# Hybrid attention and SSD block: parameter loads on the sync queue, squares behind rounding, transposes two rounds ahead, identity products at the start

### Which function is being tuned?

```python
h = rms_norm(x, norm_mix_g)
u = h @ w_in                      # 2048 x 12352: q | k | v | z | x,B,C | dt
A = dilated_window_attention(...) # 16 heads of 128, three dilations
B = ssd_mixer(...)                # conv, SiLU, chunked scan in two directions, gated norm
x = x + concat(A, B) @ w_out      # 4096 x 2048
x = x + relu(rms_norm(x, norm_mlp_g) @ w_up) ** 2 @ w_down   # 2048 x 8192, 8192 x 2048
```

### What was edited?

Ten small loads (conv, gain and bias rows) are issued by the sync queue behind the fourth slot of pieces, no longer by ScalarE at its start. On ScalarE and VectorE the squares of a piece come behind its rounding and behind the rounding of the chunk. Before the first chunk TensorE transposes two pieces of x in place of three, and makes sixteen products of the identity with itself between them and four behind; after that each round of transposes stands two rounds ahead of its chunk in place of three. The transposes of the parameter rows move from chunk 2 to chunk 4. The sites of the bias product (behind chunk 5) and of `dt_unit` (behind chunk 6) stay.

```diff
@@ sync
                         load(3 * w + r, j, [in_cols(j, COL_X + 256 * g, 256), in_cols(j, COL_B + 128 * g, 128),
                                             in_cols(j, COL_C + 128 * g, 128)])
+                        if m is None and s == 3:
+                            sp.dma_start(rowsA[:, :], conv_w[0, 0:4, :].rearrange("k (t p) -> (k t) p", p=P)).then_inc(rows_in, 16)
+                            sp.dma_start(rowsB[0:32, :], conv_w[0, 4, :].rearrange("(t p) -> t p", p=P)).then_inc(rows_in, 16)
...
+                            sp.dma_start(reltab[:, :], bias_table).then_inc(relw_in, 16)
+                            sp.wait_ge(consts, 4)
+                            sp.dma_start(relw[0:BUCKETS, :], rel_bias).then_inc(relw_in, 16)
                         if m is None and s == 5:
                             sp.dma_start(dt_raw[:, :, :], w_in_v[:, :, COL_DT:COL_DT + 64]).then_inc(dtw_in, 16)
@@ scalar
-            act.dma_start(rowsA[:, :], conv_w[0, 0:4, :].rearrange("k (t p) -> (k t) p", p=P)).then_inc(rows_in, 16)
...
-            act.wait_ge(consts, 4)
-            act.dma_start(relw[0:BUCKETS, :], rel_bias).then_inc(relw_in, 16)
@@ scalar
             for R in range(CH):
-                x_square(R)
                 x_high(R)
                 high(0, R)
+                x_square(R)
@@ tensor
+            def idle_matmuls(i0, i1):
+
+                for i in range(i0, i1):
+                    ins = mm(bank_pair(1)[:, i % 2, 0:P], ident[:, :], ident[:, :], True, True)
+
...
-            for R in range(3):
-                rows_round(R)
+            rows_round(0)
+            idle_matmuls(0, 16)
+            rows_round(1)
+            idle_matmuls(16, 20)
@@ tensor
                 chunk_by_tokens(r, j, r, actT_hi, actT_lo, 0)
                 if s in (9, 17):
                     turn_unit(0, s // CH - 1)
-                if s + 3 < CH:
-                    rows_round(s + 3)
+                if s + 2 < CH:
+                    rows_round(s + 2)
                 if s == 5:
                     pe.wait_ge(relw_in, 32)
                     pe.wait_ge(xl_ready, 8)
                     mm(M1[0:HEADS, :], relw[:, :], reltab[:, :], True, True).then_inc(rel_done, 1)
-                if s == 2:
+                if s == 4:
                     param_transposes()
                 if s == 6:
                     dt_unit()
```

More of the change, by code:

```diff
@@ L325, in ssd_window @@
                                             in_cols(j, COL_C + 128 * g, 128)])
+                        if m is None and s == 3:
+                            sp.dma_start(rowsA[:, :], conv_w[0, 0:4, :].rearrange("k (t p) -> (k t) p", p=P)).then_inc(rows_in, 16)
+                            sp.dma_start(rowsB[0:32, :], conv_w[0, 4, :].rearrange("(t p) -> t p", p=P)).then_inc(rows_in, 16)
+                            sp.dma_start(rowsB[32:64, :], conv_b[0].rearrange("(t p) -> t p", p=P)).then_inc(rows_in, 16)
+                            sp.dma_start(rowsB[64:80, :], norm_mix_g[0].rearrange("(t p) -> t p", p=P)).then_inc(rows_in, 16)
+                            sp.dma_start(rowsB[80:96, :], norm_mlp_g[0].rearrange("(t p) -> t p", p=P)).then_inc(rows_in, 16)
+                            sp.dma_start(rowsB[96:112, :], ssd_norm_g[0].rearrange("(t p) -> t p", p=P)).then_inc(rows_in, 16)
+                            sp.dma_start(rowsB[112:113, :], q_norm_g[0:1, :]).then_inc(rows_in, 16)
+                            sp.dma_start(rowsB[113:114, :], k_norm_g[0:1, :]).then_inc(rows_in, 16)
+                            sp.dma_start(reltab[:, :], bias_table).then_inc(relw_in, 16)
+                            sp.wait_ge(consts, 4)
+                            sp.dma_start(relw[0:BUCKETS, :], rel_bias).then_inc(relw_in, 16)
                         if m is None and s == 5:
```

### Where does the old version spend its time?

The page is one execution under the profiler, slowest core; times in us unless marked ns, Lnnn a source line. Parts: engine busy times, 40 slices in busy tenths (PEclk is TensorE's granted clock), DMA queues, the critical chain, the costliest instruction groups (busy, mean ns, idle before and its releaser), DMA issues.

```text
span 1535.4 us, 20663 instructions
## 1 busy us (share of the span) xinstructions
PE 1519.7 (99%) x7166; PEld 1255.5 (82%) x7166; DVE 944.6 (62%) x1248; ACT 773.1 (50%) x1099; POOL 24.8 (2%) x36
## 2 busy tenths in 40 slices
PE   7999999999999999999999999999999999999998
PEld 5878888888888888888888888888888888888887
DVE  6788888888766666655554545454545445544542
ACT  6387777786644454544444444334433344333531
POOL 0000000000000000000000000000000000000000
PEclk9999999999999999999999999999999999999999
DMA  9676666665665666565556665666566656666564
GB/s 267 219 222 193 191 191 181 190 191 165 182 182 170 181 179 181 178 229 187 188 186 188 182 191 189 194 186 189 188 192 193 189 181 190 192 192 185 182 192 136
DMA packets 188213, 290.98 MB, mean 190 GB/s; under 512 B 13646, under 2 KB 69328, under 8 KB 188161
## 3 DMA queue, kind: packets, MB, share of 16 engines
q1 hardware_dynamic: 185440, 286.85, 62.2%
q10 hardware_dynamic: 2720, 3.45, 0.7%
HBM read 288.05 MB, written 5.34 MB: 191 GB/s over the span
## 4 chain that ended last, share of the span: by engine, by line
PE 96%; DVE 2%; ACT 0%; DMA 0%; issue 0%; SPq 0%; DVEq 0%; POOL 0%; ACTq 0%
PE psum L1211 93%; PE psum L1472 1%; DVE w_lo L797 1%; PE psum L1233 1%; PE psum L1312 0%; PE psum L1332 0%; PE psum L1249 0%; DMA x_in<-in_x 0%; DVE conv L837 0%; PE psum L1259 0%; ACT w_hi L489 0%; DVE dt_p L1041 0%; SPq L307 0%; DVE dt_r L1059 0%; DVE conv L833 0%
## 5 line engine op out<-in xcount | busy, mean ns | idle before, releaser
L797 DVE TENSOR_TENSOR w_lo<-raw,w_hi 128x1024 fp32r<-128x1024 f32 x512 | 608.6, 1220 | 134.7 <-ACT w_hi L489 131.1
L489 ACT ACTIVATE w_hi<-raw 128x1024 fp32r<-128x1024 f32 x512 | 522.9, 1054 | 294.0 <-DMA raw<-in_w_down 144.6
L1211 PE MATMUL psum<-w_hi,actT_lo 128*128 128x512 f32 x1280 | 508.1, 397 | 0.0
L1211 PE MATMUL psum<-w_lo,actT_hi 128*128 128x512 f32 x1280 | 500.1, 391 | 0.0
L1211 PE MATMUL psum<-w_hi,actT_hi 128*128 128x512 f32 x1280 | 499.9, 391 | 0.0
L1211 PEld LDWEIGHTS psum<-w_hi,actT_hi 128*128 128x128 f32 x1280 | 240.9, 188 | 51.5
L1211 PEld LDWEIGHTS psum<-w_hi,actT_lo 128*128 128x128 f32 x1280 | 241.0, 188 | 50.9 <-issue 3.6
L1211 PEld LDWEIGHTS psum<-w_lo,actT_hi 128*128 128x128 f32 x1280 | 241.1, 188 | 46.8
L1211 PE MATMUL psum<-w_hi,hid_lo 128*128 128x512 f32 x512 | 199.5, 390 | 0.0
L1211 PE MATMUL psum<-w_hi,hid_hi 128*128 128x512 f32 x512 | 199.2, 389 | 0.0
L1211 PE MATMUL psum<-w_lo,hid_hi 128*128 128x512 f32 x512 | 199.2, 389 | 0.0
(11 more groups left out here) (196 smaller groups left out, 990.9 us busy)
## 6 DMA issues: line engine op xcount, KB each, us to landing
raw<-in_w_in SPq DMA_DIRECT2D x128, 512.0 KB
raw<-in_w_up SPq DMA_DIRECT2D x128, 512.0 KB
raw<-in_w_down SPq DMA_DIRECT2D x128, 512.0 KB
raw<-in_w_out SPq DMA_DIRECT2D x64, 512.0 KB
raw<-in_w_in SPq DMA_DIRECT2D x64, 256.0 KB
raw<-in_w_in SPq DMA_DIRECT2D x128, 128.0 KB
decay<-decay_rows SPq DMA_DIRECT2D x16, 512.0 KB, 5.3
rel_tiles<-rel_rows ACTq DMA_DIRECT2D x1, 3072.0 KB, 23.2
```

Of the source, the lines that this page charges most:

```text
L489: act.activation(w_hi[j][:, :, :], raw[j][:, :, :], ACT.Copy).then_inc(hi_ready, 1)
L797: tt_(w_lo[j][:, :, :], raw[j][:, :, :], w_hi[j][:, :, :].bitcast(f32), ALU.subtract).then_inc(lo_dve, 1)
L1211: return pe.matmul(o, lhsT, rhs, start=first, stop=last, **kw)
```

### How fast was the old version?

| | before |
|---|---|
| time, median of 3 | 1536.33 us (1535.97 to 1536.65) |
| profiled execution | 1537.11 us, span 1535.4 us |
| PE busy | 1519.7 us (99%) |
| DVE, ACT busy | 944.6 us (62%), 773.1 us (50%) |
| PE busy in 0 to 5, 5 to 10, 10 to 15, 35 to 40 us | 1.05, 1.44, 4.13, 4.12 us |
| PE waits by the list of waits: x pieces, gain rows, xbc, dt_lo | 4.4, 3.8, 1.9, 0.9 us |
| chain that ended last | PE 96%, DVE 2% |

### What did the forecast say?

The prediction took the kernel to be bound by TensorE, working almost without a gap. A later dt start (+1.2 us) and, in the likeliest case, late pieces (+0.3) gave 1537.8 us, range 1534.2 to 1541.2.

### What happened to the run time?

Change in run time: +0.31%.

| | before | after |
|---|---|---|
| median | 1536.33 us (7 executions, 1535.24 to 1537.85) | 1541.11 us (7 executions, 1540.31 to 1543.31) |
| ratio | | 1.0031, 95% interval 1.0021 to 1.0041 |
| profiled execution | 1537.11 us, span 1535.4 us | 1540.53 us, span 1538.8 us |
| PE busy | 1519.7 us | 1524.5 us |
| instruction packets on queue q8 | 32 (0.52 MB) | 51 (0.84 MB) |

The changed kernel is slower by 0.31%, 4.8 us between the medians.

What follows compares the result with a forecast made beforehand.

Steps and rivals of the forecast that it cites:

- within 0.2%: Whole kernel: time stays within 0.2% of the kernel before, given a chance of 0.78.
- late pieces of x: Sync queue at the start: ten transfers ahead of pieces 4 to 7 send the last nearly 5 us later, costing 0 to 3 us.
- The warmed first chunk saves 2.3 us: Start of TensorE: identity products warm the clock, first chunk still starts near 11.6 us, about 2.3 us saved if warm.
- About 2 us of new idle time ahead of the bias product: Behind chunk 5: eighth transposes directly precede the bias product, which waits for x's eighth low part; about 2 us idle.
- The dt products start at 39.0 to 39.6 us, 1.2 us later: dt products: they wait for VectorE's dt_lo, its list 0.4 us longer by the last square; start 1.2 us later than 38.11.
- A wait costs its own length: TensorE's waits at the start: counted as idle time only, about 2 us ahead of the bias product.
- The rest of the kernel keeps its time: Behind the first 45 us: the change reaches the end only by what it moves TensorE's work there; no further cost.

### Why was the prediction too low?

The prediction was 1537.8 us, 1.5 us slower, with a range of 1534.2 to 1541.2 us and "within 0.2%" as the likeliest case. Measured were 1541.11 us, 4.8 us slower or 0.31% (0.21 to 0.41%): the right side and, barely, in the range, but more than three times the forecast loss, and in the class (slower by over 0.2%) that was given a chance of 0.16. That it lies in the range is partly luck: the upper end was made by up to 3 us for late pieces of x, which cost nothing on top, and what the time has in their place was not in the sum.

**Main cause.** The start of the kernel ends later although it begins faster: the products for dt, which TensorE reaches behind chunk 6, start at 39.85 us in place of 38.11. They start 7.19 us behind the low part (the remainder, made by VectorE) of the eighth piece of x, and did so in every run with the square put last but one (7.39); before, it was 6.66. The eighth low part is 1.21 us later, and the square now put last adds 0.53. Two parts of the change each make the eighth low part late alone. Ten parameter loads on the sync queue ahead of the last pieces of x send the last piece at 25.75 us in place of 22.83; with the transposes three rounds ahead again, but the loads left there, TensorE waited 2.72 us for a piece, and dt started at 40.05. And with each round of transposes two chunks ahead in place of three, the eighth round stands behind chunk 5; with the loads back on ScalarE (and the identity products in fewer instructions) dt still started at 39.96. With both undone dt started at 37.11 us and the kernel took 1536.01 us, against 1540.63 with both: 4.6 us. In the trace of the changed kernel the start makes 1.80 of the 3.47 us of lag. The other 1.67 us are a second cause, nearly as large: eighty instructions more in TensorE's program, behind which its loop over the MLP's quarters begins two passes with a gap.

Point by point:

- *The warmed first chunk saves 2.3 us.* Right. The sixteen products took 5.16 us (5.14 to 10.30; 4 to 7 were forecast), the first chunk started at 11.55 us, warm (at the high clock), and took 2.85 us in place of 5.26. The windows list 6 or 7 matmuls of TensorE in each microsecond from 5 to 8 us and 12 from 9 to 11: the clock rose during the identity products. The granted-clock column does not show this start: it reads 1.00 in both kernels from 5 to 17 us, also where a product of the old first chunk took 0.63 us, as long as where it reads 0.50.
- *About 2 us of new idle time ahead of the bias product.* Right: 1.93 us.
- *The dt products start at 39.0 to 39.6 us, 1.2 us later.* The mechanism was right; they started at 39.85, 1.74 us later. What ended the wait was dt_lo (the remainder of the weights for dt) from VectorE, whose list from the eighth low part had grown from 5.29 to 5.82 us by the square now put last (0.4 us were forecast).
- *The late pieces cost 0 to 3 us on top, 0.3 in the likeliest case.* The delay was real (2.9 us at the last piece, not nearly 5), but adding it to the cost of the later transposes was the wrong step. In the changed kernel TensorE's only wait for x that the list of waits shows is 0.2 us: the pieces and the later transposes are ready together, and the two costs lie on top of one another. Undoing only one showed no earlier dt (40.05 and 39.96 us).
- *A wait costs its own length.* The sum counted idle time only. After waits of 1.8 to 2.3 us of idle TensorE the granted clock fell in some traces and not in others, and once not after 2.72 us. In the changed kernel it was 0.50 from 36 to 39 us, behind the new wait; that was hidden, since filling this wait with products kept chunk 6 fast and still left dt at 40.45. Behind the wait for xbc (a later input of TensorE from VectorE, near 87 us), where nothing hides it, it cost 1.6 us in the profiled execution with five wide identity products, and nothing in those of the kernels before and after, with the same 1.8 us of waiting. The Trainium skill's page "TensorE: Matmul & The Clock Gate" says in Part 1 that the clock gate is seen at half or full only, with nothing between (it names a further state only for three or more busy cores of a die). The rows agree: the granted clock reads 0.50 in whole stretches and 1.00 elsewhere, with products of 0.63 us beside 0.39.
- *The rest of the kernel keeps its time.* This was left out of the sum, and failed. The twenty identity products are eighty instructions (20743 on the page in place of 20663), and they shift the loop over the MLP's quarters in TensorE's program. The loop then began its second and third pass with a gap, near 1178 and 1356 us, and the lag grew by 0.90 and 0.77 us; instruction packets rose from 32 to 51. Eighty instructions added to the kernel before, elsewhere, brought the same two gaps and 51 packets; the same identity work in twenty instructions had no gaps and 32.

On this last point the Trainium skill's page "Runtime: NRT & Kernel Launch", section "Instruction fetch mechanics", says that TensorE's instruction memory holds 2048 instructions, refilled in blocks of 16 KiB, and that a taken branch to a target outside the present window has to fetch it before it can go on. The trace agrees with the block: (0.84 - 0.52) MB / 19 packets is about 17 KB each. A pass of the loop is about 1,600 matmuls and weight loads in the trace (801 and 800 from 1027.44 to 1205.14 us before; waits and branches are not counted), not far below that size; that the place of its start against the blocks decides is argued from this and not shown.

What stays open: 4.8 us lie between the medians and 3.4 between the profiled executions. Falls of the clock behind waits that nothing hides are the likely rest, but no trace shows them in the changed kernel. The record lists a mean granted clock for each of its executions: 0.999 for the profiled one (1540.53 us), 0.997 for the slowest (1543.31), but 0.998 for the fastest (1540.31) as well, so it does not decide. Nor is it fully settled why the row loads' return gave 2.1 us in the median (1538.50 against 1540.63) while dt began at the same time; about half of it goes with how many executions of each kernel lie some 2 us above the others, as both profiled ones do, each with a fall of the clock in its trace.

### What carries over to other kernels?

A gain at the front of one engine's list lasts only to its next wait for another engine: follow the change to the last wait of its stage (here dt_lo) and take the later of the two delays, not their sum. Filler instructions lengthen the program of an engine, and here its long loop paid for that a thousand microseconds later; compare the instruction packets before and after, and prefer one wide product to four narrow ones (five of 512 columns added 20 instructions, twenty of 128 columns 80). When a wait is filled, look where the idle time went: here it moved 6 us on, to a place where the low clock that followed was no longer hidden.

### What did the runs show of the hardware?

The granted clock of TensorE fell to 0.50 after idle times of only 1.84 to 2.29 us, but not each time: behind the same wait for xbc (1.82 to 1.85 us) products took 0.39 us in the profiled executions before and after, and 0.63 us at first in that with five wide products; and it did not fall behind a wait of 2.72 us for x with the transposes three rounds ahead again. It also fell while the trace lists TensorE as busy, with forty matmuls of 4 columns from 84.84 to 90.27 us (0.54 in 88 to 89 us). A loop on TensorE began its second and third pass without a gap or, with eighty instructions more that ran once, over a thousand microseconds earlier, with gaps of 0.4 to 0.6 us and 0.67 to 0.90 us more lag at each.
